# Layer 1's queries first, and one modulation chunk from the projection to the norm

**Profile.** The page is one execution under the profiler, slowest core; times in us unless marked ns, Lnnn a source line. Parts: engine busy times, 40 slices in busy tenths (PEclk is TensorE's granted clock), DMA queues, the critical chain, the costliest instruction groups (busy, mean ns, idle before and its releaser), DMA issues.

```text
span 647.9 us, 10980 instructions; the slowest of 8 cores (631.1 to 647.9 us)
## 1 busy us (share of the span) xinstructions
PE 563.8 (87%) x4432; PEld 467.0 (72%) x4432; DVE 406.4 (63%) x668; ACT 229.1 (35%) x381; POOL 257.6 (40%) x188
## 2 busy tenths in 40 slices
PE   1568999699999889898999988999886999999982
PEld 0328888588889669697899978999786766456620
DVE  0547698999943878848998988577539434320001
ACT  0016523522257734353343434332443434310200
POOL 0000866838778117433545544576674300000000
PEclk9967999799999999999999999999897899989997
DMA  7989888467739769989998999999999299999990
GB/s 221 327 253 283 248 235 262 134 184 232 234 131 263 258 203 287 274 244 290 296 291 231 294 277 255 255 293 246 253 261 243 110 308 327 328 299 313 328 338 18
DMA packets 136704, 164.02 MB, mean 253 GB/s; under 512 B 6151, under 2 KB 105294, under 8 KB 136398
## 3 DMA queue, kind: packets, MB, share of 16 engines
q1 hardware_dynamic: 125552, 136.78, 70.9%
q10 hardware_dynamic: 11102, 26.54, 13.6%
HBM read 161.70 MB, written 1.61 MB: 252 GB/s over the span
## 4 chain that ended last, share of the span: by engine, by line
PE 47%; DMA 20%; DVE 15%; POOL 5%; ACT 5%; issue 3%; SPq 3%; ACTq 0%; DVEq 0%; POOLq 0%
PE banks L643 9%; PE banks L601 8%; PE banks L602 8%; PE banks L603 8%; POOL w L588 5%; DMA raw<-in_ffn_w 4%; DMA raw<-in_ada_w 3%; DMA late<-in_ffn_w 3%; ACT w L1372 3%; DMA xtok<-in_x 2%; DMA out_hgrn<-PX 2%; SPq L1325 2%; DVE Kd L2161 2%; PE banks L719 2%; DVE Qd L2161 2%
## 5 line engine op out<-in xcount | busy, mean ns | idle before, releaser
L588 POOL TENSOR_TENSOR w<-raw,w 128x512 fp32r<-128x512 f32 x167 | 243.1, 1482 | 255.7 <-ACT w L1372 255.6
L601 PE MATMUL banks<-h_hi,w 128*128 128x256 f32 (+1 forms) x600 | 176.1, 294 | 18.7 <-POOL w L588 7.2
L602 PE MATMUL banks<-h_lo,w 128*128 128x256 f32 (+1 forms) x600 | 171.5, 286 | 0.0
L603 PE MATMUL banks<-h_hi,w 128*128 128x256 f32 (+1 forms) x600 | 171.2, 285 | 0.0
L1372 ACT ACTIVATE w<-raw 128x2048 fp32r<-128x2048 f32 (+2 forms) x66 | 110.7, 1681 | 75.8 <-PE banks L603 41.0
L601 PEld LDWEIGHTS banks<-h_hi,w 128*128 128x128 f32 (+1 forms) x600 | 116.0, 193 | 28.2 <-issue 15.1
L602 PEld LDWEIGHTS banks<-h_lo,w 128*128 128x128 f32 (+1 forms) x600 | 116.2, 194 | 0.2
L603 PEld LDWEIGHTS banks<-h_hi,w 128*128 128x128 f32 (+1 forms) x600 | 116.1, 193 | 0.2
L588 DVE TENSOR_TENSOR w<-raw,w 128x512 fp32r<-128x512 f32 (+1 forms) x66 | 80.2, 1248 | 29.2 <-ACT w L1372 28.7
L726 PE MATMUL banks<-raw,cond 128*32 128x256 f32 x448 | 34.8, 437 | 22.9 <-DMA raw<-in_ada_w 22.9
L601 PE MATMUL banks<-u_hi,w 128*128 128x256 f32 x176 | 50.6, 287 | 2.8 <-POOL w L588 2.8
(11 more groups left out here) (390 smaller groups left out, 894.2 us busy)
## 6 DMA issues: line engine op xcount, KB each, us to landing
raw<-in_ada_w SPq DMA_DIRECT2D x28, 1024.0 KB, 10.2
raw<-in_ffn_w SPq DMA_DIRECT2D x44, 512.0 KB, 10.9
vada_raw<-in_ada_w ACTq DMA_DIRECT2D x20, 1024.0 KB, 10.8
raw<-in_w_in_even SPq DMA_DIRECT2D x18, 1024.0 KB, 10.0
raw<-in_ffn_w SPq DMA_DIRECT2D x16, 704.0 KB, 10.7
raw<-in_ffn_w SPq DMA_DIRECT2D x9, 1024.0 KB, 19.1
late<-in_ffn_w SPq DMA_DIRECT2D x9, 1024.0 KB, 15.9
part<-in_ffn_w SPq DMA_DIRECT2D x8, 1024.0 KB, 18.3
```

The lines of the kernel that those rows point to most:

```text
L588: eng.tensor_tensor(low_part(s)[:, at:to], whole_raw(u, at, to), high(s)[:, at:to].bitcast(F32), ALU.subtract).then_inc(S[done], 1)
L601: pe.matmul(out, s_hi, m_hi, start=first and j == 0, stop=False)
L602: pe.matmul(out, s_hi, m_lo, start=False, stop=False)
L603: mm = pe.matmul(out, s_lo, m_hi, start=False, stop=last and j == len(terms) - 1)
```

**Timings so far.**

| | before |
|---|---|
| median time, 2 runs | 646.31 us |
| the profiled execution | 649.94 us |
| its span on the slowest core (core 1) | 647.9 us (all cores: 631.1 to 647.9) |
| PE (TensorE matmul) busy | 563.8 us, 87% |
| DVE (VectorE) busy | 406.4 us, 63% |
| ACT (ScalarE) busy | 229.1 us, 35% |
| POOL (GpSimd) busy | 257.6 us, 40% |
| transfers | 164.02 MB, mean 253 GB/s |
| chain that ended last, by engine | PE 47%, DMA 20%, DVE 15%, POOL 5%, ACT 5% |

**Computes.**

```
# every layer: adaLN modulation of the norms and gated residuals
mod = silu(cond) @ ada_w + ada_b                  # 6 chunks of 1024 columns per layer, 12 in all
h = rms_norm(x, norm1_g) * (1 + scale) + shift
# layer 0 (even): h @ w_in_even, HGRN2 scan and mLSTM, @ w_out_even, gated residual
# layer 0 FFN: (silu(h @ w1) * (h @ w3)) @ w2, gated residual
# layer 1 (odd):
qc, kc, vc, cq, ckv, kr = split(h @ w_in_odd)     # queries, keys, values, latent queries, latent keys, rotary key
qm = rms_norm(cq, q_norm_g) @ w_uq                # latent attention: queries
km, vm = ckv_n @ w_uk, ckv_n @ w_uv               # ckv_n = rms_norm(ckv, kv_norm_g), cached context appended
oc = window_attention(rope(qc), rope(kc), vc, sink)
od = attention(qm, [km, rope(kr)], vm)
x = x + gate * (concat(oc, od) @ w_out_odd)       # then the FFN of layer 1, final norm
```

**Patch.**

- One of the 12 modulation chunks (4 units of 1 MB) leaves the place between the weight units of layer 0's input projection; all later chunks move up by one place, and the last chunk (the FFN gate of layer 1) is made at layer 1's norm. Two of its units are loaded into buffers of the VectorE share during layer 0's down projection, two in the common order between in1 3 and in1 2; all four are multiplied on TensorE around the norm's sums.
- At layer 1 VectorE norms the core's own queries (hq) first, then all rows. TensorE begins with the query projections cq and qc, then the latent keys ckv beside the norm; kc, kr and vc follow. ScalarE takes cq and qc out between tiles of the norm.
- The unit in1 3 gets 2 of its 4 low pieces from VectorE; GpSimd starts in1 2 only when the norm is done. ScalarE splits in1 4 after the norm's root.
- The caches and the constants of layer 1 are loaded ahead of the four out1 units and no longer between them.

```diff
@@ -141,7 +141,7 @@
-ADA_PLACES = {"start": 8, "in0": 4, "levels": 4, "mlstm": 8, "mlstm_norm": 2, "norm1": 2, "ffn0": 20}
+ADA_PLACES = {"start": 8, "in0": 0, "levels": 4, "mlstm": 8, "mlstm_norm": 2, "norm1": 2, "ffn0": 20, "norm2": 4}
 assert sum(ADA_PLACES.values()) == 48
@@ -177,7 +177,7 @@
-    return 4 if name == "in0" and i < 2 else 2 if (name == "up0" and i >= 2) or (name == "out0" and i == 3) else 1 if name == "down0" else 0
+    return 4 if name == "in0" and i < 2 else 2 if (name, i) == ("in1", 3) or (name == "up0" and i >= 2) or (name == "out0" and i == 3) else 1 if name == "down0" else 0
@@ -231,6 +231,7 @@
     add("in1", 1, DT, 256, 3)
+    ada("norm2", 2)
     add("in1", 1, DT, 256, 2)
@@ -537,6 +541,8 @@
             fetch_at.setdefault(("up", at) if at < FT else ("down", at - FT), []).append(n)
+        fetch_at.setdefault(("down", 4), []).append(VADA)
+        fetch_at.setdefault(("down", 5), []).append(VADA + 1)
         block = ctx.enter_context(nc.Block())
@@ -770,10 +776,18 @@
                         release[u] = (adas.done, adas.at[("ada", n // 4)] + 1)
-                        columns_to(n // 4)
+                        if place != "norm2":
+                            columns_to(n // 4)
                     if between is not None:
                         between = None
+
+            def kept_modulation(i):
+
+                n = kept[i]
+                pe.wait_ge(vada_in[i], 16 * ((VADA + 2 - i) // 3 + 1))
+                mm = strips(ada_bank(n), n % 4, vada_raw[:, i, :].rearrange("p (k n) -> p k n", k=2))
+                mark(mm, ("ada", n))
@@ -1079,7 +1093,10 @@
+            kept_modulation(0)
             stat(2)
+            kept_modulation(1)
+            modulation("norm2", 2)
             in1 = lambda i: number[("in1", i)]
@@ -1136,31 +1153,36 @@
-            first_features([("ckv", 0), ("ckv", 1), ("kc",)], [(in1(3), 0), (in1(3), P), (in1(2), 0)], 24)
+            wide(("cq",), [(half, in1(5 + half), k, 0, (2 - half) * P, hq[:, k, :], 0) for k in range(DT) for half in range(2)],
+                 lambda k: pe.wait_ge(S["hq_ready"], k + 1))
+            wide(("qc",), [(half, in1(half), k, 0, 2 * P, hq[:, k, :], 0) for k in range(DT) for half in range(2)])
+            first_features([("ckv", 0), ("ckv", 1)], [(in1(3), 0), (in1(3), P)], 24)
+            dense.was_read(pe, ("cq",))
+            back("cq", (P, TQ), cq_tok)
+            dense.was_read(pe, ("qc",))
+            back("qc", (P, P), qc_tok)
+            features(("kc",), in1(2), 0)
             pe.wait_ge(S["cache_in"], 16 * 7)
                                     (2 * P, cin_c[:, 0:P]), (3 * P, cin_c[:, P:2 * P])])
+            square_sums("ckv_norm", sq, 0)
             out = dense.fill(pe, ("kr",))
             release[in1(4)] = (dense.done, dense.at[("kr",)] + 1)
-            square_sums("ckv_norm", sq, 0)
+            square_sums("cq_norm", cq_sq, 2)
             features(("vc",), in1(2), P)
-            wide(("cq",), [(half, in1(5 + half), k, 0, (2 - half) * P, hq[:, k, :], 0) for k in range(DT) for half in range(2)],
-                 lambda k: pe.wait_ge(S["hq_ready"], k + 1))
-            dense.was_read(pe, ("vc",))
-            turn(misc, ("v",), [(c * P, rt[:, 0, c * P:(c + 1) * P]) for c in range(NCH)])
+            columns_to(12)
             pe.wait_ge(S["odd_in"], 16)
             rotate(("rot", 0), turn_s, kT[:, 0:T], T)
-            wide(("qc",), [(half, in1(half), k, 0, 2 * P, hq[:, k, :], 0) for k in range(DT) for half in range(2)])
-            dense.was_read(pe, ("cq",))
-            back("cq", (P, TQ))
+            dense.was_read(pe, ("vc",))
+            turn(misc, ("v",), [(c * P, v_features[:, c * P:(c + 1) * P]) for c in range(NCH)])
             misc.was_read(pe, ("rep",))
@@ -1252,7 +1271,7 @@
             for u, (name, i, kt, cols) in enumerate(units):
-                if (name, i) == ("out1", 2):
+                if (name, i) == ("out1", 0):
                     dense.filled(sp, ("down", 0, DT - 1))
@@ -1266,7 +1285,7 @@
                     elif u == first_far:
-                        sp.wait_ge(S["vada_used"], VADA)
+                        sp.wait_ge(S["half_used"], marks[("ada", kept[1])])
                     elif u >= first_far and buffer_of[u] < first_late:
@@ -1346,6 +1365,8 @@
                     mask_weights(*masked_after[s - 1])
+                if units[u][:2] == ("in1", 2):
+                    pool.wait_ge(S["h_ready"], 24 + DT)
                 low_pieces(pool, s, 0, shares[s][0], "lo_ready")
@@ -1382,13 +1403,15 @@
-            def norm(n, base):
+            def norm(n, base, between=None):
                 bk = misc.filled(act, ("stat", n))
                 l, k = n // 2, 3 * (n % 2)
+                if n == 2:
+                    split_to(split_index[number[("in1", 4)]] + 1)
                 if n == 0:
@@ -1401,6 +1424,8 @@
                                    bias=mod[:, l, 8 * k + m:8 * k + m + 1]).then_inc(S["hhi_ready"], 1)
+                    if between is not None and m in between:
+                        between[m]()
@@ -1436,7 +1462,6 @@
                     fetch_vada(("down", m))
-                split_to(split_index[number[("in1", 4)]] + 1)
@@ -1657,8 +1682,6 @@
-            norm(2, 24)
-
             def take(key, dst):
@@ -1700,48 +1723,50 @@
+            def take_cq():
+                bk = dense.filled(act, ("cq",))
+                act.activation(cq_tok[:, 0:P], bk[:, 0:P], ACT.Copy)
+                act.activation(cq_tok[0:TQ, P:2 * P], bk[0:TQ, P:2 * P], ACT.Copy).then_inc(dense.read(("cq",)), 1)
+
+            def take_qc():
+                bk = dense.filled(act, ("qc",))
+                act.activation(qc_tok.rearrange("p (j g e) -> p g j e", j=2, g=2),
+                               bk[:, 0:2 * P].rearrange("p (g j e) -> p g j e", g=2, j=2), ACT.Copy)\
+                    .then_inc(dense.read(("qc",)), 1)
+
+            norm(2, 24, {3: take_cq, DT - 1: take_qc})
             for k in range(2):
                 square(sq[:, k, :], ckvf[:, k, :])
+            split_unit("uv", 1)
+            bk = misc.filled(act, ("back", "cq"))
+            act.activation(cqf[:, 0:3:2, :], bk[:, 0:P].rearrange("p (g t) -> p g t", g=2), ACT.Copy)
+            act.activation(cqf[:, 1, :], bk[:, P:P + TQ], ACT.Copy).then_inc(misc.read(("back", "cq")), 1)
+            misc.was_read(act, ("back", "cq"))
+            for k in range(3):
+                square(cq_sq[:, k, :], cqf[:, k, :])
+            evacuate(misc, ("back", "qc"), two_tiles(qc), two_blocks)
             bk = misc.filled(act, ("cache",))
             take(("kc",), kT[:, 0:T])
-            split_unit("uk", 0)
-            take(("kr",), krr[0:32, :])
             root("ckv_norm", 1, 2 * P)
             act.activation(mask_r[:, 1, :], cst("mla_mask"), ACT.Copy).then_inc(S["masks_ready"], 1)
-            split_unit("uv", 1)
+            take(("kr",), krr[0:32, :])
+            root("cq_norm", 0, 3 * P)
             for k in range(2):
                 act.activation(ckv_hi[:, k, 0:T], ckvf[:, k, :], ACT.Copy).then_inc(S["ckvhi"], 1)
-            take(("vc",), rt[:, 0, :])
-            bk = dense.filled(act, ("cq",))
-            act.activation(by_token[:, 0:P], bk[:, 0:P], ACT.Copy)
-            act.activation(by_token[0:TQ, P:2 * P], bk[0:TQ, P:2 * P], ACT.Copy).then_inc(dense.read(("cq",)), 1)
+            evacuate(misc, ("rep",), kr4[:, 0:T], lambda b: b[:, 0:T])
+            take(("vc",), v_features)
             evacuate(misc, ("v",), vt[:, 0:NCH, :], lambda b: b[:, 0:T].rearrange("p (c e) -> p c e", c=NCH))
-            evacuate(misc, ("rep",), kr4[:, 0:T], lambda b: b[:, 0:T])
-            bk = misc.filled(act, ("back", "cq"))
-            act.activation(cqf[:, 0:3:2, :], bk[:, 0:P].rearrange("p (g t) -> p g t", g=2), ACT.Copy)
-            act.activation(cqf[:, 1, :], bk[:, P:P + TQ], ACT.Copy).then_inc(misc.read(("back", "cq")), 1)
-            bk = dense.filled(act, ("qc",))
-            act.activation(by_token[:, 0:2 * P].rearrange("p (j g e) -> p g j e", j=2, g=2),
-                           bk[:, 0:2 * P].rearrange("p (g j e) -> p g j e", g=2, j=2), ACT.Copy)\
-                .then_inc(dense.read(("qc",)), 1)
-            misc.was_read(act, ("back", "cq"))
-            for k in range(3):
-                square(cq_sq[:, k, :], cqf[:, k, :])
-            evacuate(dense, ("kn", 0), kn[:, 0, :], lambda b: b[:, 0:TK])
-            evacuate(misc, ("back", "qc"), two_tiles(qc), two_blocks)
-            evacuate(dense, ("kn", 1), kn[:, 1, :], lambda b: b[:, 0:TK])
-            root("cq_norm", 0, 3 * P)
-            for j in range(2, 4):
+            for j in range(4):
                 evacuate(dense, ("kn", j), kn[:, j, :], lambda b: b[:, 0:TK])
@@ -1887,21 +1912,17 @@
             slot = lambda m: m % 4 * 2 + m // 4
-
-            def query_norm(n, scale):
-
-                l, k = n // 2, 3 * (n % 2)
-                def shifted(m):
-                    dve.wait_ge(S["hq_scaled"], DT * (n - 2) + m + 1)
```

(56 more changed lines are left out.)

**Effect.** New time over old: 1.048, so slower.

The changed kernel takes 679.32 us (median of 11 runs, 675.14 to 691.94) against 647.17 us before (10 runs in all): a ratio of 1.048, 95% interval 1.0454 to 1.0506. It is 32 us slower; 8.5 us less had been forecast. The profiled execution took 681.23 us, its slowest core (core 6) 679.3 us. In some executions the cores of one half of the chip (0 to 3 or 4 to 7) are granted a lower clock and the time is longer: the medians count every run, the ratios and intervals leave such runs out, and of the last experiment's profile only cores 0 to 3 are read for that reason.

What follows compares the result with a forecast made beforehand. It took TensorE to bound layer 0's input projection, VectorE, slowed beside GpSimd, layer 1's norm, then TensorE up to the first scores. Gains of 4.0 + 4.5 = 8.5 us took 646.3 to about 638 us, range 630 to 648 us.

Steps and rivals of the forecast that it cites:

- from the scores on TensorE and transfers merely start earlier: From layer 1's first scores to the end: work on TensorE and transfers only starts earlier; no further gain or loss counted.
- The side that was named: Around layer 1's norm: late modulation weights hold TensorE and the queries, key weights queue after; 16 us of transfers give 653 us.
- The four units taken from the projection, counted as 4.0 us: Layer 0's input projection: four modulation units, 1.00 us each on the chain, leave it, a gain of 4.0 us.
- The 4 MB that should fit into the hole: Around layer 1's norm: 4 MB more transfers, some 16 us, mostly fit where DMA engines stood nearly idle for ten us.
- The queries first, counted as 4.5 us: Layer 1's norm: query projections of 3.60 and 3.60 us move ahead, the keys' 2.7 us leaves the hole; 4.5 us gained.
- The two terms counted as nothing: Layer 1's norm: query norm first costs the latent one 4 us on VectorE; GpSimd's wait gives about as much back.

Runs made afterwards that it cites:

- the last experiment: Against the changed kernel with one buffer swapped, two modulation units fetched during layer 0's down projection cut to 64 of 1024 columns: 661.39 us against 668.13 us.
- the kernel with the freed buffer: Against the changed kernel, out1 1 takes the second late modulation unit's buffer, not that of in1 3: 654.39 us; 668.13 us on another chip.

**Why the prediction was wrong: the moved units handed a needed buffer to the wrong neighbour.**

**The main cause.** The change made the kernel 32 us slower (679.32 against 647.17 us), and some 25 us of that are one wait in the queue of transfers. Two modulation units newly stand in the common order of weight units, between the units in1 3 and in1 2 of layer 1's input projection. The ring of six buffers turns by two, and uq 0, a weight unit of the latent queries, gets the buffer of in1 3. The list that hands used buffers to the later units (turn_of) still gives that buffer to out1 1, a unit of layer 1's output projection. SyncE issues transfers in order, so it stood 33.4 us before out1 1, until the uq product behind the first scores was done, and the weights of layer 1's FFN waited with it: two stretches of ten us with a DMA share of 0.01 and 0.00 (core 6). The tail, from the first attention scores to the end, rose from 119.3 to 143.2 us. With that single buffer replaced by the idle one of the second modulation unit, the changed kernel took 654.39 us and the tail 119.6 us. With a collision of the same kind put into the kernel before, by exchanging two names in the list so that out1 2 waits for the uq product, that kernel took 667.35 against 647.27 us and its tail 137.1 us. Taking the cause away and putting it in alone agree.

The Trainium skill, page "DMA: Bandwidth & Descriptors", section "Anatomy of one DMA — SWDGE (gpsimd) path", notes that "DMA engines do not wait on semaphores": the issuing sequencer waits before it dispatches. The trace agrees for SyncE's queue: for the last 20 us of its wait the 16 engines had a share of 0.01 and less.

**The step that failed.** The prediction said that "from the scores on TensorE and transfers merely start earlier". It took the tail as a fixed length that slides with the first scores and put a longer tail at nothing; measured, the tail grew by 24 us. Its transfers start when SyncE may issue them, which is a question of who held each buffer last. The prediction counted bytes against idle time (4 MB, most of which fits into a stretch with a share of 0.16) and never asked for the releases. The idle stretch itself was such a wait in the kernel before: its queue stood 18.3 us before out1 3, whose buffer held the weights uk and uv until GpSimd had made their last low parts. Core 1 before, waits of the queue from 490 to 525 us:

```profile
SPq L1284 <- POOL w L588: 19.7, 2, 18.3
```

The change was open to that question: it reorders the list of buffers (turn_of) and adds units ahead of it in the ring.

**The side that was named.** The strongest way to a slower kernel was said to be late modulation weights, with the queries behind them on TensorE, for 653 us. That TensorE stands long before modulation weights there was not seen: on cores 0, 3 and 6, from 480 to 510 us, it waited at most 0.2 us for them, and 1.4 to 2.4 us for query weights. That the kernel without the collision took 654.4 us, near that figure, is a coincidence: the next points tell where its time went.

**The four units taken from the projection, counted as 4.0 us.** The chunk's four units had been 1.00 us pieces each on the chain through layer 0's input projection, and without them the weight units did follow each other faster: 5.76 us from one unit's outputs on ScalarE to the next one's where it had been 6.94 us (core 0). Yet the first level of the scan starts 65.1 us after the first norm's sums, against 62.2 us before; with the chunk back in the projection it is 62.3 us. The term came out as a loss of 2.9 us. VectorE, making the decays, was nearly as long: before, on core 0, its last product for them (km) was done at 97.85 us and TensorE came to it at 99.1 us. Now VectorE is the bound. Core 0 after, waits of TensorE from 85 to 106 us, then the timelines of GpSimd and of VectorE there:

```profile
PE banks L923 <- DVE km L2116: 7.6, 1, 7.6
```

```profile
93.59 5.16 POOL L594 TENSOR_TENSOR w<-raw,w 128x512 fp32r<-128x512 f32 x4 [5.45 <-ACT w L1393]
```

```profile
91.83 0.28 DVE L2126 TENSOR_TENSOR PFSI<-PFSI 128x128 f32<-128x128 f32 x1
92.15 0.41 DVE L2112 TENSOR_SCALAR PFSI<-PFSI,oml,lb 128x256 f32<-128x256 f32 x1
92.60 0.29 DVE L2113 TENSOR_SCALAR kb<-PFSI 128x256 f32<-128x256 f32 x1
92.93 0.43 DVE L2116 TENSOR_TENSOR km<-kf,kb 128x256 f32<-128x256 f32 x1
...
93.74 1.35 DVE L2126 TENSOR_TENSOR PFSI<-PFSI 128x128 f32<-128x128 f32 x1
95.13 1.23 DVE L2112 TENSOR_SCALAR PFSI<-PFSI,oml,lb 128x256 f32<-128x256 f32 x1
96.40 1.23 DVE L2113 TENSOR_SCALAR kb<-PFSI 128x256 f32<-128x256 f32 x1
97.67 1.37 DVE L2116 TENSOR_TENSOR km<-kf,kb 128x256 f32<-128x256 f32 x1
```

TensorE waits 7.6 us for km; before, it waited for nothing there. The faster weights also start GpSimd on the next unit at 93.59 us, where it had been 101.33 us, after VectorE's last group. So that group now runs beside it: kb takes 1.23 us where the one before it took 0.29 us, km 1.37 where it took 0.43. The Trainium skill, page "SBUF — State Buffer", section "SBUF: two separate sides", tells of a port pair of VectorE and GpSimd that one instruction holds as an exclusive lock; these rows agree, in that the slowed ones each last about as long as one piece of GpSimd (5.16 us for four). By an estimate from the rows, the four slowed operations took 5.18 us where the same four of the group before took 1.41 us, so some 3.8 of the 7.6 us of waiting are this overlap and the rest is VectorE's own length. No run here separates the two.

**The 4 MB that should fit into the hole.** The moved units' 4 MB were to fill the stretch in which the transfers had been nearly idle (510 to 520 us on core 1 before), and most of them were counted as free. None lies in such a stretch. Half are fetched in layer 0's down projection, issued at 447.88 and 461.88 us (core 0), the other half from 467.89 us on, and from 440 to 480 us that core's DMA shares are 0.90 to 0.99. With only a sixteenth of the first half fetched, the kernel with the freed buffer took 661.39 us, with the full fetch 668.13 us on the same chip. The term had been put at nothing, and its first half alone is some 6 to 7 us; the second half's price no run here shows.

**The queries first, counted as 4.5 us.** This held: from the third norm's sums to the first scores it takes 38.9 us instead of 44.1. Alone, with the chunk back in its old place, the new order took 643.09 against 647.27 us, and that stage 37.9 us. The two terms counted as nothing, the query norm ahead of the latent one on VectorE and GpSimd's wait for the norm, are in these figures too and were not measured apart.

**What to carry to other kernels.**

When a change inserts units into a ring of buffers, work out afresh which unit holds each buffer last, and read the waits of the issuing queue: one unit behind a late release holds up every transfer after it, and here the price appeared 50 to 100 us later as waits for weights. A piece on the chain is worth its length only up to the next engine's own; look at who would be waited for without it. Before moving bytes into a hole, check at what time each of them is really fetched.

**What the runs showed of the hardware that was not expected.**

The four modulation units taken out of layer 0's input projection had kept TensorE busy, and with them went its clock. In the stretch from 95 to 105 us of core 0, before and then after (the granted clock is the third number from the end, the DMA share the second):

```profile
95.00:105.00 10.00, 10.00 (x72) 8.86 (x71) 8.04 (x21) 1.91 (x1) 3.67 (x3) 1.00 0.98 299
```

```profile
95.00:105.00 10.00, 5.91 (x27) 5.91 (x28) 6.31 (x11) 0.00 (x0) 3.75 (x3) 0.50 0.32 112
```

After the 7.6 us of waiting the granted clock is 0.50, the lower of the two levels (1.2 GHz), where it was 1.00 (2.4 GHz). The 16 products of the scan's first level, which follow, then take 421 ns each by their median, where they took 275 ns. In this stretch the eight cores read 0.50 to 0.73 after the change, 1.00 before it, and 1.00 again with the units put back.
